# Attention output products as block products in one pipeline with the gates, and row norms in one stage

## What was changed

1. The products with `w_o_a` and `w_o_b` become four quads each, half as deep as the gates' quads. All sixteen quads stand in one pipeline: four for `w_o_a`, four gates, two gates, two for `w_o_b`, two gates, two for `w_o_b`.
2. The squares of the row norm move into the stages before it: into the end of the second experts' stage for the first layer, and into `stage_out` of the first layer for the second. The context rows of the first layer come earlier, into a free slot of the ring.
3. Row norm and both column stages become one stage. The issue of the first weights that stood in them is gone.
4. `K.load_rows` moves from the merge to `stage_out`. In the experts' stage each gathered half has its own semaphore.

```diff
 # end of the experts' stage
-                    dve.wait_ge(X.gathered[t], 32 * X.layers)
+                    dve.wait_ge(X.gathered[t][0], 16 * X.layers)
                     dve.scalar_tensor_tensor(H[:, t, :], Y0[:, t, :], X.gates[:, t, 0:1], H[:, t, :], ALU.mult,
                                              ALU.add).then_inc(*V(f"b{t}"))
                     at(f"b{t}")
+                    dve.wait_ge(X.gathered[t][1], 16 * X.layers)
...
+                if l == 1:
+                    act.wait_ge(K.ctx_landed, 16)
+                    for i in (4, 5, 0, 1, 2, 3):
+                        if i < NT:
+                            act.wait_ge(*V.at(f"n{i}"))
+                        act.wait_ge(*S.at({4: "rs", 5: "ss4", 0: "ss5"}.get(i, f"ss{i - 1}")))
+                        act.activation(B.y[:, :], K.H[:, i, :] if i < NT else K.ctx_first[:, i - NT, :], ACT.Square,
+                                       accum_out=K.row_ss[:, i:i + 1]).then_inc(*S(f"ss{i}"))
...
 # stage_row_norm
                 K.keep_rows(sp)
                 if l == 0:
-                    K.load(sp, B.C[:, :, :], K.A["ctx_2"][0].rearrange("(t p) d -> p t d", p=P))
-                K.w.issue(sp, K.w.used + 1)
+                    sp.dma_start(B.C[:, :, :], K.A["ctx_2"][0].rearrange("(t p) d -> p t d", p=P)).then_inc(K.ctx_landed, 16)
...
                 pe.wait_ge(*S.at("ln"))
-                keep_busy(K, pe, 0, 3)
+                keep_busy(K, pe, 0, 2)
+                for x, src, ii in (("t", Xn, range(NT)), ("u", Cn, (4, 5))):
+                    for i in ii:
+                        pe.wait_ge(*scaled(i))
+                    for k in range(KD):
+                        if x == "u":
+                            pe.wait_ge(*(V if k % 2 else S).at(f"c{k}"))
+                        for t, i in enumerate(ii):
+                            mm = pe.transpose(ps[k][:, t * P:(t + 1) * P], src[:, t, k * P:(k + 1) * P], K.c("ident"))
+                        mm.then_inc(*E(f"{x}{k}"))
...
-                for i, (x, y, t) in enumerate(tiles):
-                    if l == 0 and i == NT:
-                        act.wait_ge(K.loaded, K.n_loaded)
-                    act.activation(y[:, t, :], x[:, t, :], ACT.Square, accum_out=ss[:, i:i + 1]).then_inc(*S(f"q{i}"))
-                act.wait_ge(*S.at(f"q{len(tiles) - 1}"))
-                act.activation(ss[:, :], ss[:, :], ACT.Ln, scale=1.0 / D, bias=K.c("eps")[:, 0:1]).then_inc(*S("ln"))
+                act.activation(ss[:, :], K.row_ss[:, 0:len(tiles)], ACT.Ln, scale=1.0 / D, bias=K.c("eps")[:, 0:1]).then_inc(*S("ln"))
...
 # stage_merge
+    kinds = ["oa"] * 4 + ["a"] * 4 + ["b", "b", "ob", "ob"] * 2
+    between = {0: ["S1"], 1: ["S2", "zb0", "zb1"], 2: ["zb2", "zb3", "S4"], 3: ["S3"], 8: ["S1B", "S2B"], 9: ["S4B", "S3B"]}
...
-            K.load_rows(sp)
             K.w.issue(sp, K.w.used + K.w.ring)
...
-            for i, (n, h) in enumerate(oa):
-                if i >= 8:
-                    pe.wait_ge(*(V if i % 2 else S).at(f"oa{i - 8}"))
-                for k in range(4):
-                    mm = pe.matmul(blocked(oa_bank(i), nb), w[:, k, n * P:(n + 1) * P], blocks(CA[:, k, :], h, nb), start=k == 0, stop=k == 3)
-                mm.then_inc(*E(f"oa{i}"))
...
+            F.pe_p1_p2(pe, 0)
+            F.pe_p1_p2(pe, 1)
             for q in qq:
                 F.pe_p5(pe, q)
-                if q and q - 1 not in late:
+                if q:
                     F.pe_p4(pe, q - 1)
-                F.pe_p1_p2(pe, q)
+                if q >= 2:
+                    F.pe_p1_p2(pe, q)
                 F.pe_p6(pe, q)
                 F.pe_p3(pe, q)
                 F.pe_p7(pe, q)
-                if q in late:
-                    a = NO * late.index(q)
-                    other(a)
-                    F.pe_p4(pe, q)
-                    for i in range(a + 1, a + NO):
-                        other(i)
+            F.pe_p4(pe, N - 1)
...
 # stage_out, on ScalarE, after u2 of each quad
+            def square(t):
+                q, i = t // 2, (3 if t % 2 else 1)
+                act.wait_ge(*G.at(f"h{q}_{i}"))
+                if t:
+                    act.wait_ge(*S.at(f"ss{t - 1}"))
+                act.activation(K.bank[:, 6:8, :].rearrange("p a n -> p (a n)"), squares(t), ACT.Square,
+                               accum_out=K.row_ss[:, t:t + 1]).then_inc(*S(f"ss{t}"))
...
 # second_layer
-    stage_row_norm(K, B, l, Xn, Cn)
-    stage_to_cols(K, f"mixer_cols{l}", Xn, HX[:, :, 0:T], NT, scale=B.sc[:, 0, :], shift=B.sh[:, 0, :], ahead=1)
-    stage_to_cols(K, f"mixer_ctx_cols{l}", Cn, HX[:, :, T:], 2, scale=B.sc[:, 1, :], shift=B.sh[:, 1, :], ahead=2)
+    stage_row_norm(K, B, l, K.ctx_first if l == 0 else B.C, Xn, Cn, HX)
...
     def load_gates(sp):
+        K.load_rows(sp)
         sp.wait_ge(K.loaded, K.n_loaded)
```

More of the change, by code:

```diff
@@ L43 @@
 RING = 6
+RING2 = 3
 SELECTED = 2
@@ L1496, in __init__ @@
         self.cleared = nc.alloc_semaphore("block_rows_cleared")
-        self.gathered = [nc.alloc_semaphore(f"rows_gathered_{t}") for t in range(NT)]
+        self.gathered = [[nc.alloc_semaphore(f"rows_gathered_{t}_{j}") for j in range(2)] for t in range(NT)]
         self.landed = [nc.alloc_semaphore(f"experts_landed_{i}") for i in range(MOE_SLOTS)]
@@ L1854, in _ @@
                                     sp.dma_start(over_slots[(q, part)], src).then_inc(extra_landed[part], 16)
-                sp.wait_ge(X.gathered[NT - 1], 32 * X.layers)
+                for t in tt:
+                    for j in range(2):
+                        sp.wait_ge(X.gathered[t][j], 16 * X.layers)
+                if l == 1:
+                    sp.dma_start(K.ctx_first, A["ctx_2"][0].rearrange("(t p) d -> p t d", p=P)).then_inc(K.ctx_landed, 16)
                 K.w.issue(sp, n0 + 3 * NE + RING // 2)
@@ L3096, in _ @@
                 act.wait_ge(*S.at("rs"))
-                for i, (x, y, t) in enumerate(tiles):
-                    if i % 2 == 0:
-                        act.activation(y[:, t, :], x[:, t, :], ACT.Copy, scale=ss[:, i:i + 1]).then_inc(*S(f"n{i}"))
+                for i in on_act:
+                    x, y, t = tiles[i]
+                    act.activation(y[:, t, :], x[:, t, :], ACT.Copy, scale=ss[:, i:i + 1]).then_inc(*S(f"n{i}"))
+                act.wait_ge(*V.at("h1"))
+                for x, e in (("c", "t"), ("d", "u")):
+                    dst, n, j = group(x)
+                    for k in range(0, KD, 2):
+                        act.wait_ge(*E.at(f"{e}{k}"))
+                        act.activation(dst[:, k, :], ps[k][:, 0:n * P], ACT.Identity, scale=B.sc[:, j, k:k + 1],
+                                       bias=B.sh[:, j, k:k + 1]).then_inc(*S(f"{x}{k}"))
             @block.vector
@@ L3114, in _ @@
                 dve.wait_ge(*S.at("rs"))
-                for i, (x, y, t) in enumerate(tiles):
-                    if i % 2:
-                        dve.tensor_scalar(y[:, t, :], x[:, t, :], ss[:, i:i + 1], None, ALU.mult).then_inc(*V(f"n{i}"))
+                for i in (1, 2, 3, 5):
+                    x, y, t = tiles[i]
+                    dve.tensor_scalar(y[:, t, :], x[:, t, :], ss[:, i:i + 1], None, ALU.mult).then_inc(*V(f"n{i}"))
+                dve.wait_ge(*V.at("g1"))
+                for x, e in (("c", "t"), ("d", "u")):
+                    dst, n, j = group(x)
+                    for k in range(1, KD, 2):
+                        dve.wait_ge(*E.at(f"{e}{k}"))
+                        dve.tensor_scalar(dst[:, k, :], ps[k][:, 0:n * P], B.sc[:, j, k:k + 1], B.sh[:, j, k:k + 1],
+                                          ALU.mult, ALU.add).then_inc(*V(f"{x}{k}"))
 HALF = 3 * P
@@ L3186, in __init__ @@
         self.kt, self.width, self.scale, self.tag, self.maker = tokens.kt, width, scale, tag, None
+        self.out = 0
     def weights(self, slot, i, j):
@@ L3626, in _, with stage_merge @@
                         rotate(q, i)
-def stage_merge(K, name, nb, M1, M2, CA, CB, ZB, a_quads, b_quads, tokens):
-    nc, ps = K.nc, K.ps
+def stage_merge(K, name, nb, M1, M2, CA, CB, ZB, quads, tokens, of_a, of_b):
+    nc = K.nc
     n0 = K.w.used
[L3640 to L3643, removed]
+    kinds = ["oa"] * 4 + ["a"] * 4 + ["b", "b", "ob", "ob"] * 2
+    N = len(quads)
+    qq = range(N)
     corner = ((0, 0), (0, 1), (1, 1), (1, 0))
[L3645 to L3651, removed]
+    a_quads, b_quads, ob_quads = ([q for q in qq if kinds[q] == x] for x in ("a", "b", "ob"))
+    gates = a_quads + b_quads
+    between = {0: ["S1"], 1: ["S2", "zb0", "zb1"], 2: ["zb2", "zb3", "S4"], 3: ["S3"], 8: ["S1B", "S2B"], 9: ["S4B", "S3B"]}
+    pe_l = ["P1_0", "P2_0", "P1_1", "P2_1"]
+    act_l = ["s1_0", "s1_1"]
+    dve_l = ["S1A", "S2A", "S4A", "S3A"]
@@ L3652, in stage_merge, with is_gate, is_ob @@
     pool_l = ["T1_0", "T2_0", "T3_0"]
+    def is_gate(q):
+        return q >= 0 and kinds[q] in ("a", "b")
+    def is_ob(q):
+        return q >= 0 and kinds[q] == "ob"
     for q in qq:
```

(180 more changed lines are left out.)

58 lines of the change are left out of this document (24 added, 34 removed).

## The computation

```
x_n   = rmsnorm(x, g) * (1 + scale) + shift          # the same for the context rows
p     = x_n @ w_in                                   # q, k, v, z and the gates g_a, g_b
a_att = neighbourhood attention, 8 heads             # 512 wide
b_att = grouped attention, 8 query heads             # 512 wide
m     = sigmoid(g_a) * ((a_att * silu(a_z)) @ w_o_a) + sigmoid(g_b) * ((b_att * silu(b_z)) @ w_o_b)
x     = x + gate * (m @ w_out)                       # the context rows too, in the first layer
```

## Baseline

| what | value |
|---|---|
| time, median of 3 (lowest, highest) | 3439.51 us (3438.49, 3447.8) |
| the profiled execution: time, span | 3445.88 us, 3444.0 us |
| granted clock of TensorE, mean | 0.947 |
| busy: PE, DVE, ACT, POOL | 3043.1, 1181.0, 843.9, 498.5 us |
| merge, first of the two layers: first direct product starts | 2526.18 us |
| merge, second layer: first quad starts | 3263.97 us |
| second layer: transposes of the columns start, projections start | 2846.93, 2854.68 us |
| first layer: transposes start, projections start | 2047.52, 2055.27 us |
| DVE's scaling of the last routed rows ends (L2271 of the experts' stage) | 2027.76 us |
| a load of 2 MB of `w_in`, issue to landing, median | 7.8 us |
| a GpSimd weight sum of 128x512 (L3337): mean; while DVE sums too | 1.38 us; 2.68 us |

### One profiled run, no edit

How to read it: one execution, slowest core, us unless ns; L and a number is a source line. 1 busy time by engine, 2 the same in 40 slices (tenths; PEclk the granted TensorE clock), 3 DMA queues, 4 the chain that set the end, 5 groups by cost and what they waited for, 6 DMA issues and landing times. The chain is left out here.

```text
span 3444.0 us, 41937 instructions
## 1 busy us (share of the span) xinstructions
PE 3043.1 (88%) x16815; PEld 1719.8 (50%) x16815; DVE 1181.0 (34%) x2248; ACT 843.9 (25%) x1772; POOL 498.5 (14%) x462
## 2 busy tenths in 40 slices
PE   8998999887777699888878749999999989999999
PEld 4446974322222567433222226555655536656785
DVE  2435644200000526640000042365630134376513
ACT  1411243000000214410000033345421113345310
POOL 0014510200000000220000011200014211210152
PEclk9999999998988799999889879999999999999999
DMA  6431514899997725279999942121021023121221
GB/s 216 171 135 67 216 50 172 342 427 403 406 409 328 269 98 172 62 284 426 405 424 410 422 163 49 48 48 50 1 74 49 25 86 92 48 48 50 74 74 61
DMA packets 174516, 633.20 MB, mean 184 GB/s; under 512 B 70222, under 2 KB 72684, under 8 KB 148336
## 3 DMA queue, kind: packets, MB, share of 16 engines
q1 hardware_dynamic: 147696, 475.65, 36.6%
q10 hardware_dynamic: 8064, 114.30, 7.9%
q0 software_dynamic: 18560, 40.50, 3.3%
HBM read 590.71 MB, written 67.05 MB: 191 GB/s over the span
## 5 line engine op out<-in xcount | busy, mean ns | idle before, releaser
L1637 PE MATMUL banks<-weight_ring,experts_xT 128*32 128x512 f32 (+1 forms) x2240 | 362.3, 608 | 27.5 <-DMA weight_ring<-in_moe_w 15.8
L1655 PE MATMUL banks<-weight_ring,experts_hT 128*32 128x512 f32 (+1 forms) x1216 | 261.4, 665 | 123.1 <-DMA weight_ring<-in_moe_w 121.2
L1637 PEld LDWEIGHTS banks<-weight_ring,experts_xT 128*32 128x32 f32 (+1 forms) x2240 | 107.7, 119 | 228.5 <-issue 220.5
L1655 PE MATMUL banks<-cols,experts_hT 128*32 128x512 f32 (+1 forms) x448 | 175.7, 665 | 39.1 <-DMA cols<-in_moe_w 39.1
L1655 PEld LDWEIGHTS banks<-weight_ring,experts_hT 128*32 128x32 f32 (+1 forms) x1216 | 73.1, 128 | 252.6 <-DMA weight_ring<-in_moe_w 135.5
L2925 ACT ACTIVATE rows<-banks,pairs_low 128x768 f32<-128x768 f32 (+1 forms) x160 | 130.3, 814 | 183.8 <-DVE pairs_low L2979 90.8
L1637 PE MATMUL banks<-cols,experts_xT 128*32 128x512 f32 (+1 forms) x640 | 170.8, 601 | 2.8 <-DMA experts_slot<-in_moe_w 2.8
L718 PE MATMUL banks<-cols,weight_ring 128*128 128x512 f32 x384 | 169.9, 598 | 1.1 <-PEq L302 1.1
L2898 PE MATMUL banks<-token_cols,weight_ring 128*128 128x512 f32 (+1 forms) x384 | 168.2, 547 | 0.1
L1637 PE MATMUL banks<-experts_slot,experts_xT 128*32 128x512 f32 (+1 forms) x448 | 156.6, 597 | 1.2 <-issue 1.2
L1699 DVE COPY experts_y<-banks 128x512 f32<-128x512 f32 x32 | 22.1, 692 | 379.7 <-PE banks L1655 379.7
(11 more groups left out here) (541 smaller groups left out, 5433.7 us busy)
## 6 DMA issues: line engine op xcount, KB each, us to landing
weight_ring<-in_moe_w SPq DMA_DIRECT2D x96, 2048.0 KB, 22.7
weight_ring<-in_moe_w ACTq DMA_DIRECT2D x36, 2048.0 KB, 15.8
cols<-in_moe_w SPq DMA_DIRECT2D x22, 2048.0 KB, 24.0
experts_slot<-in_moe_w SPq DMA_DIRECT2D x20, 2048.0 KB, 23.8
cols<-in_moe_w ACTq DMA_DIRECT2D x18, 2048.0 KB, 15.6
weight_ring<-in_w_in SPq DMA_DIRECT2D x16, 2048.0 KB, 7.8
weight_ring<-in_w_ada SPq DMA_DIRECT2D x12, 2048.0 KB, 12.1
weight_ring<-in_a_w_in SPq DMA_DIRECT2D x8, 2048.0 KB, 11.4
```

The lines of the kernel that those rows point to most:

```text
L1637: mm = pe.matmul(bank[a:a + n, :], self.xT[:, 4 * part + k, a:a + n], slots(r, part)[:, k, c:c + 512], start=part == k == 0, stop=part == ...
L1655: mm = pe.matmul(self.out[c][a:a + n, :], self.hT[:, f, a:a + n], slots(r, 2)[:, f, c * 512:c * 512 + 512], start=f == 0, stop=f == 3)
```

## Forecast, written ahead of the run

TensorE was taken to bound the merge, with the row norms also on the path. Terms of -15.5, -10.4, -5, -5, +5.5 and -2 us summed to -32 us, giving 3407 us, range 3394 to 3421.

## On the chip

Faster: a run takes 0.75% less time than it did.

The changed kernel took 3418.92 us (median of four runs, 3414.37 to 3420.75); the kernel before, in the runs beside it, 3441.03 us (3438.49 to 3447.8). The ratio is 0.9925, with a 95% interval of 0.9905 to 0.9945: 18.9 to 32.7 us were saved, 25.8 us by the ratio. The spans of the two profiled executions are 3444.0 and 3418.9 us.

A forecast was written before the change was run, and what follows sets the result against it.

The forecast's parts named there:

- The merges: Both layers' merges: 56 matmuls in place of 64 per four quads save 17.2 us, less 1.5 given back: -15.5 us.
- the split gathers: Experts' stages: gathering in halves with separate semaphores gives about 1 us in each stage, -2 us.
- The 1.5 us given back for the last product's wait: End of each merge: the last P4 waits for its eviction with nothing between, 1.5 us for both layers.
- Squares and columns of the first layer: First layer's row norm: six squares move ahead, -10.4 us; one stage for norm and columns, -2.5 us.
- Squares and columns of the second layer: Second layer's row norm: one square stays in the tail, -5 us; one stage for norm and columns, -2.5 us.
- The missing issue of the first weights: First layer's projections: weights issued only in that stage, 1 MB must land in front of TensorE, +5.5 us.
- The strongest way to end slower: Merges' short quads: GpSimd's weight sums set the pace and TensorE's clock falls at the weights' wait; about 3446 us, slower 0.02.

## Looking back

### Why the prediction was right, and where its terms were off

The main cause of the measured outcome is that TensorE has fewer float32 matmuls to do in the merges, which it bounds: 14 in place of 16 for each half-deep quad. The merges fell from 230.23 to 220.46 us and from 154.59 to 148.55 us, 15.8 us together, of 25 us in all. With one product of each such quad computed twice, so that the count was 16 again, the merges took 230.45 and 155.63 us, and the whole kernel 3435.5 us. Most of the other 10 us come from the row norms: the moved squares and the one stage for norm and columns gave 19.0 us, of which a load of weights that was no longer issued ahead took 8.1 back.

The prediction said 3407 us, a range of 3394 to 3421, and faster with a chance of 0.92. The measured 3418.9 us lies near the upper end of the range: about 32 us were forecast and 25.8 measured by the ratio. The mechanism of each gain was right but for the split gathers, and the loss was too small. The terms as measured add up to -26.7 us. One by one:

- **The merges, forecast -15.5 us, measured -15.8.** Its 17.2 us were the price of 16 matmuls less in each layer, at 0.645 and 0.43 us each. Computing one product of each half-deep quad twice returned 17.1 us. The 1.5 us given back for the last product's wait were right in kind: TensorE was idle for 1.15 and 0.70 us ahead of it, and the merges' idle time grew by 0.9 us in all.
- **Squares and columns of the first layer, forecast -12.9 us, measured -12.4.** From the experts' last rows to the start of the projections' stage it fell from 27.5 to 15.1 us. The squares that moved ahead, and with them the wait of 6.1 us for the context rows, gave 10.5 us up to the table load ahead of the logarithm (forecast 10.4), and the one stage for norm and columns 1.9 us behind it (forecast 2.5).
- **Squares and columns of the second layer, forecast -7.5 us, measured -6.6** (23.2 to 16.6 us from the last output product to the first projection). The squares gave 5.25 us of it (forecast 5) and the one stage 1.3 (forecast 2.5). The stretch with the output stage fell by 8.25 us, but 1.7 us of that are not the norm's: in the profiled execution of before, the output stage's first 32 pieces took 15.67 us, and 13.97 us after. With the norms alone, behind the same old merge and the same wait, they took 13.97 us too. With the new merge alone they did as well, and in that kernel the second layer's output stage was the slower one instead (55.36 us against 53.86).
- **The missing issue of the first weights, forecast +5.5 us, measured +8.1 in the kernel that put it back.** This is the term that was mis-sized. With the first weights issued early again, the way from the experts' last rows to the first quad of the projections fell from 45.1 to 37.0 us. The forecast counted 1 MB as part of a 7.8 us load of 2 MB. It left out two things. The load was issued only at 2044.29, behind the table of the same stage, and landed 6.4 us later, so TensorE stood idle for 7.99 us (1.71 with the early issue). And the idle time was paid for again in the clock: the granted clock of the next stretch was 0.91 in place of 1.00, and the first 32 pieces took 12.73 us in place of 10.56 (10.59 with the early issue). The Trainium skill, page "TensorE: Matmul & The Clock Gate", section "HAM oscillation — how this bites in real kernels", describes this very sequence, a wait for DMA after which the next tile starts at the low clock; the trace agrees, by those numbers.
- **The split gathers, forecast -2 us, measured about 0.** VectorE no longer waits for both halves of a gathered row at once, which was to bring 1 us in each experts' stage. This is the step whose mechanism failed, in the first of the two stages. There the time from the first gather to the next stage fell from 29.7 to 27.3 us. But the stage after it puts its sums of tokens where the rows lay, and so waits until their store has landed, and that store stands behind the weights in the queue. Below are the rows of before and then of after: the first of these weights and the store as SyncE issues them, and VectorE's sum:

```profile
1133.61 0.39 SPq L117 DMA_DIRECT2D weight_ring<-in_kv_w  x1
...
1148.31 0.37 SPq L176 DMA_DIRECT2D kept_rows<-rows  x1
...
1159.29 1.22 DVE L3151 TENSOR_TENSOR rows<-cols 128x1024 f32<-128x1024 f32 x1 [4.59 <-DMA kept_rows<-rows]
```

```profile
1134.58 0.40 SPq L118 DMA_DIRECT2D weight_ring<-in_kv_w  x1
...
1145.60 0.37 SPq L180 DMA_DIRECT2D kept_rows<-rows  x1
...
1160.21 1.23 DVE L3197 TENSOR_TENSOR rows<-cols 128x1024 f32<-128x1024 f32 x1 [8.43 <-DMA kept_rows<-rows]
```

VectorE arrives 2.9 us earlier and waits 3.8 us longer. The store of the rows lands 14.6 us after its issue in place of 11.0. In all six profiled kernels VectorE's sum starts 25.4 to 25.7 us after the first of those weight loads was issued, whether the store was issued 10.7 or 15.1 us ahead of that sum: the time goes with the loads, and the earlier store gained nothing. (No run moved the loads alone.) The page "DMA: Bandwidth & Descriptors" of the Trainium skill, section "Queues, rings and completion order", says that each DMA engine consumes descriptors in ring order; the trace agrees in that the store, issued 2.7 us earlier, landed later.

The loads themselves are issued when all gathers have landed, and that came later: 15.8 to 16.9 us after the first gather in the four profiled kernels with split gathers, 15.0 in the two without. Two to four of GpSimd's eight gathers in a stage took 1.3 to 1.9 us there, after the start of VectorE's sums, which now begin earlier; most others take 0.94 to 0.99. So from the first gather to the sum it took 41.4 to 42.5 us with split gathers and 40.5 to 40.7 without, about 1 us lost. In the second experts' stage about 1 us was kept (27.4 to 27.9 us from the first gather to the last row, 28.5 and 28.8 without). That VectorE's sums made the gathers slower was not tested by a run of its own.

What is left between the spans, 2.1 us more up to the second gathers and 1.4 us more in projections and attention, lies within what the same code differs by from one profiled execution to another: the first layer's projections and attention took 470.9 us before and 473.4 us with the new merge alone, and the stretch between the two experts' gathers 877.7 to 885.9 us in the four kernels with split gathers.

The strongest way to end slower was GpSimd's weight sums setting the pace of the half-deep quads, with the clock falling at the new wait. The prediction gave no working for its price, about 7 us over the kernel before. The first half did not happen. GpSimd was busy for 98.4 us of 220.5 in the first merge and 90.5 of 148.6 in the second; the sums in half-deep quads of the first merge mostly took 0.73 us each, one 1.98 beside VectorE's, and such a quad lasts 9.0 or 6.0 us on TensorE. (The mean of 1.38 us that the table of before gives for the sum of L3337 is that of the fourth sum, L3349, in the first merge; L3337 has 1.47, from 1.29 alone and 2.7 beside VectorE's.) The second half did happen, with a price of 2.2 us.

### What to carry to other kernels

Where TensorE is busy without a gap, price a change by the number of its matmuls and the distance of evictions, and take the work of the other engines only as a condition. Here seven products in place of eight gave the computed 17 us, less 1.3 us of waits, since one product (1.29 or 0.86 us) lasts longer than an eviction (0.49 or 0.38 us). When stages are fused, follow each prefetch that stood in them: one dropped line that issued 1 MB ahead cost 8 of the 12.4 us that the fusion had won in that layer. A gain ahead of a stage that waits for a transfer is only kept as far as the transfers ahead of it in the queue start earlier as well.

### What the runs showed of the hardware

- TensorE's granted clock after a short wait was not the same from execution to execution. Below is the first layer's output stage in the kernel before and then with the norms alone, behind the same merge and the same 2.01 us of idle time. The granted clock was 0.89 in the first and 1.00 in the second. A difference of 1.5 to 2 us in one stage of one trace need not belong to the change.

```profile
2756.41 15.67 PE L3261 MATMUL banks<-weight_ring 128*128 128x512 f32 x32 [2.01 <-PEq L3695]
```

```profile
2752.43 13.97 PE L3308 MATMUL banks<-weight_ring 128*128 128x512 f32 x32 [2.01 <-PEq L3742]
```

- GpSimd's sums were slower beside VectorE's: in the changed kernel one of 128x256 took 0.73 us alone and 1.98 us beside VectorE's sum of 128x1536, which took its usual 1.76 us.
- A store's landing went by what stood ahead of it in its queue: 25.4 to 25.7 us after the issue of the first load there, in six kernels, while the store's own issue moved by 4.4 us against the landing.
- The times up to the experts' gathers varied between profiled executions of the same code: 1115.7 to 1126.6 us from the start to the first, 877.7 to 885.9 us on to the second, with the DMA engines busy for 0.74 of the latter. Totals of ten runs left ratios with an interval of 0.3 to 0.4% of the time, while the merges repeated within 0.4 us.
